# Attention values with both halves of V in one stationary tile, softmax sums on GpSimd, and a new early order of GpSimd

## The chip, the cores and the metric

The kernel runs on one core of a Trainium2 chip. The metric is the device time of one execution in microseconds (us), lower is better. The engines are TensorE (PE; its weight loads are PEld), VectorE (DVE), ScalarE (ACT), GpSimd (POOL) and SyncE (SP), which issues most DMAs. Each runs its own queue in order; they meet at semaphores.

## The reference, cut to what matters

One layer of a diffusion backbone over 1024 latent tokens and 256 context tokens, width 1024: a token mixer (eight-head latent attention, a multi-scale pooling group and a convolution group, then one output projection), and a mixture of 32 experts with a shared one. The change lies in the attention and in what is computed beside it:

```python
s_nope = jnp.einsum('bqhd,bkhd->bhqk', qn_b, kn_all)
s_rope = jnp.concatenate([
    jnp.einsum('bqhr,bkr->bhqk', qr0_b, kr_ctx),
    jnp.einsum('bqhr,bkr->bhqk', qrr_b, kr_lat)], axis=-1)
p = jax.nn.softmax((s_nope + s_rope).astype(jnp.float32) * ATTN_SCALE, axis=-1)
return jnp.einsum('bhqk,bkhd->bqhd', p.astype(v_all.dtype), v_all)
```

Eight heads, 1024 queries, 1280 keys, value width 64, everything in float32. Beside it run the pooling mixer (means over windows of 2, 4, 8 and 16 tokens less the token itself) and the convolution (31 taps over 256 channels, layer norm, SiLU, a 256x256 projection).

## The kernel before

**Stages.** Stage 1 (to about 262 us of the trace) normalises the tokens, sums the modulation vectors from a large weight matrix in 24 pieces (`sum_piece` on VectorE, letter "s", for the last 16), projects to q, kv, pooling and convolution columns and prepares the first head. Stage 2 is attention (262 to 637). Stage 3 is output projection, router and experts.

**A pass.** `PASSES` = 16: head g // 2, query half g % 2 (512 queries). A pass has `NT` = 10 steps, one for each tile of 128 keys; `STEPS` = 160. In step s TensorE computes the scores transposed (keys by queries, `scores`, L1366 to L1368, into bank 2 or 3), one part of the row maxima of the next pass (`row_pass`, in steps 0, 1, 3, 5 and 7), the small work of the step's slots (`slot`: q, k and rotated q of the next head, the shift, the sums and their inverses, pooling and convolution pieces), and then the value products of step s - 2 (`values`, `LAG` = 2).

**Rounded halves.** Products at high precision are made of rounded (fp32r) parts: a number is a high half, rounded, plus a low half, the difference. Scores are k_hi q_hi + k_lo q_hi + k_hi q_lo. Values are v_hi p_hi + v_lo p_hi (L1382, L1383) + v_hi p_lo (L1385). A value tile is 128 columns wide: 64 of V, and 64 that are 1 in `V_hi` and 0 in `V_lo`, so that rows 64 to 127 of the output bank hold the softmax sums.

**ScalarE in step s:** `exp` (L1521) into a ring of three `prob` buffers, then the rounding cast `prob_hi` (L1523), then copies of the slots. After the last value product of a pass, `keep_sums` (L1528) copies the sum rows out, the slot "sum" turns them, VectorE takes reciprocals, the slot "inv" spreads them, and `keep_output` (L1788, VectorE) multiplies the output bank by them.

**VectorE in step s:** low half of the probabilities of step s - 1 (`low_half`, L1778) in six key tiles of ten, the row maximum (`keep_max`, L1766 and L1769, a reduction over 1024 columns of PSUM), `keep_output`, splits of the next head (L1664, L1671, L1756), convolution taps (`tap`, L1645, 62 of them, both operands in SBUF) evenly until step 66, slot copies, and the convolution's statistics and norm (L1819, L1826). `TAP_END`, `CONV_Y`, `CONV_NORM`, `CONV_YT`, `CONV_SILU` and `CONV_PW` name the steps.

**GpSimd:** the pooling sums (L1913 to L1927), the rotary step of a head (`rope_q`, L1894 and L1878 to L1883), memsets (`presets` among them), and in attention the low half (L1942) of key tiles 1, 3, 6 and 8 (`POOL_LO`). Before attention it does both pooling halves, then `rope_q(0)`, then the memsets. `FILL` and `FILL_LAST` say how many "s" and taps ("t") VectorE does behind which copy in stage 1; `first` does one tap behind each group of first-head copies from the third on.

## Time and profile before

| | us |
|---|---|
| device time, median of 3 runs | 1539.93 (1538.16 to 1542.34) |
| the profiled execution, device time | 1543.88 |
| its span, first to last instruction | 1541.9 |
| TensorE busy | 1394.8 |
| VectorE busy | 871.6 |
| ScalarE busy | 532.3 |
| GpSimd busy | 469.6 |

All rows are of that one profiled execution. Times within it count from its first instruction. A view of groups gives for each line, engine and shape the count, the busy time, the mean duration in ns, and the idle time of the engine just before with what ended it ("<-"). A view by stage gives busy time of each engine in a stretch with the number of instructions, and the granted TensorE clock as a share of full speed. TensorE's instructions overlap one another, so that their durations add up to more than the time that passes.

### The profile page before, as it was taken

To read this page: it belongs to the slowest core of one execution; us is meant where nothing else is said; L and a number is where in the kernel's file an instruction comes from. 1 tells how busy PE (TensorE), PEld (TensorE's weight loads), DVE (VectorE), ACT (ScalarE), POOL (GpSimd) and SP (SyncE) were. 2 spreads that over 40 slices of the span, in tenths; PEclk is the share of its full clock that TensorE was granted. 3 is DMA by queue.
4 is the path that set the end of the run, shared out by engine and by line. 5 is a ranking of instruction groups with operands and counts; after the bars stand their busy time and mean duration, and the time that the engine had idled before them with its cause. 6 is when DMAs were issued, how large, how long until landed. Compare 5 with 4: busy or idle time off the path is not lost.

```text
span 1541.9 us, 22695 instructions
## 1 busy us (share of the span) xinstructions
PE 1394.8 (90%) x7589; PEld 1037.7 (67%) x7590; DVE 871.6 (57%) x1635; ACT 532.3 (35%) x1017; POOL 469.6 (30%) x586
## 2 busy tenths in 40 slices
PE   4999984999989999999999899899999999999950
PEld 1545542776766777544434688898988989989950
DVE  5258774979775566245428545545455454554446
ACT  0300233766667677412120133222332222232212
POOL 1000256433322232143500132333333333333327
PEclk9999996999999999999999999999999999999985
DMA  9824320000000100511061799959699798885453
GB/s 322 288 83 136 110 86 0 1 1 1 1 0 8 55 33 23 190 56 41 28 214 51 262 330 346 311 110 325 161 347 286 217 293 233 259 246 107 95 143 157
DMA packets 133221, 229.49 MB, mean 149 GB/s; under 512 B 6285, under 2 KB 100870, under 8 KB 133126
## 3 DMA queue, kind: packets, MB, share of 16 engines
q1 hardware_dynamic: 117302, 170.67, 31.8%
q0 software_dynamic: 15872, 58.20, 16.0%
q8 instruction: 28, 0.46, 0.1%
q14 instruction: 19, 0.16, 0.0%
HBM read 187.96 MB, written 42.47 MB: 149 GB/s over the span
## 4 chain that ended last, share of the span: by engine, by line
PE 52%; DMA 22%; DVE 11%; POOL 5%; issue 4%; ACT 3%; DVEq 1%; SPq 1%; POOLq 0%; ACTq 0%
DMA acc_rows<-arena,id_out 20%; PE psum L700 9%; PE psum L591 6%; PE psum L711 4%; PE psum L1189 4%; PE psum L615 4%; PE psum L1206 3%; PE psum L1382 2%; PE psum L1366 2%; PE psum L1385 2%; PE psum L1342 2%; PE psum L1367 2%; PE psum L1368 2%; DVE arena L1645 2%; DVE arena L972 2%
## 5 line engine op out<-in xcount | busy, mean ns | idle before, releaser
L700 PEld LDWEIGHTS psum<-arena 128*128 128x128 f32 x2560 | 292.0, 193 | 13.6 <-issue 9.7
L700 PE MATMUL psum<-arena 128*128 128x128 f32 x2560 | 295.2, 276 | 5.6 <-issue 3.7
L972 DVE SCALAR_TENSOR_TENSOR arena<-psum,w_now,gates 128x512 f32<-128x512 f32 x108 | 76.1, 747 | 189.8 <-DMA acc_rows<-arena,id_out 170.1
L711 PE MATMUL psum<-parts 128*128 128x512 f32 x648 | 163.6, 402 | 15.1 <-DVE parts L965 14.9
L763 ACT ACTIVATE arena<-psum 128x128 f32<-128x128 f32 x108 | 30.0, 277 | 350.8 <-PE psum L700 350.8
L711 PEld LDWEIGHTS psum<-parts 128*128 128x128 f32 x648 | 118.7, 190 | 42.2 <-DVE parts L965 19.4
L1521 ACT ACTIVATE arena<-psum 128x512 f32<-128x512 f32 x160 | 95.5, 597 | 86.5 <-PE psum L1368 82.7
L1053 POOL DMA_INDIRECT acc_rows<-arena,id_out x54 | 107.3, 1988 | 27.3 <-issue 27.3
L1942 POOL TENSOR_TENSOR prob_parts<-arena,prob_parts 128x512 fp32r<-128x512 f32 x43 | 58.9, 1371 | 177.7 <-ACT prob_parts L1523 177.6
L591 PE MATMUL psum<-arena 128*128 128x512 f32 x256 | 111.1, 592 | 1.5 <-DVE arena L1788 1.5
L700 PEld LDWEIGHTS psum<-arena,arena_b 128*128 128x128 f32 x896 | 101.6, 192 | 3.3 <-issue 2.4
L700 PE MATMUL psum<-arena,arena_b 128*128 128x128 f32 x896 | 102.6, 275 | 1.0 <-issue 1.0
L743 ACT ACTIVATE arena<-psum,mod 128x128 f32<-128x128 f32 x220 | 82.7, 456 | 58.4 <-PE psum L681 58.4
L1769 DVE TENSOR_REDUCE top<-psum 128x1 f32<-128x1024 f32 x64 | 78.0, 1220 | 18.1 <-PE psum L1342 17.8
L591 PEld LDWEIGHTS psum<-arena 128*128 128x128 f32 x256 | 48.1, 190 | 59.6 <-issue 59.6
L1189 PE MATMUL psum<-arena_b 128*128 128x512 f32 x192 | 84.9, 602 | 0.0
L961 DVE TENSOR_TENSOR arena<-psum,arena 128x128 f32<-128x128 f32 x108 | 31.0, 287 | 91.6 <-ACT arena L763 91.6
L1645 DVE SCALAR_TENSOR_TENSOR arena<-arena,col 128x1024 f32<-128x1024 f32 x60 | 81.1, 1356 | 0.3
L938 DVE TENSOR_SCALAR arena<-psum,mod 128x128 f32<-128x128 f32 x220 | 75.0, 405 | 1.7 <-PE psum L681 1.7
L1366 PE MATMUL psum<-parts 97*128 97x512 f32 x160 | 67.1, 420 | 1.8 <-ACT parts L1436 1.1
L1385 PE MATMUL psum<-prob_parts,parts 128*128 128x512 f32 x160 | 64.1, 400 | 4.8 <-DVE prob_parts L1778 4.6
L1523 ACT CAST prob_parts<-arena 128x512 fp32r<-128x512 f32 x107 | 66.4, 620 | 3.4
(287 smaller groups left out, 2366.6 us busy)
## 6 DMA issues: line engine op xcount, KB each, us to landing
arena<-in_exp_wg SPq DMA_DIRECT2D x24, 1024.0 KB, 8.9
arena<-in_exp_wu SPq DMA_DIRECT2D x24, 1024.0 KB, 12.4
arena<-in_exp_wd SPq DMA_DIRECT2D x24, 1024.0 KB, 15.6
arena<-in_ada_w SPq DMA_DIRECT2D x19, 1024.0 KB, 5.2
arena_b<-in_exp_wg SPq DMA_DIRECT2D x8, 1024.0 KB, 8.5
arena_b<-in_exp_wu SPq DMA_DIRECT2D x8, 1024.0 KB, 12.1
arena_b<-in_exp_wd SPq DMA_DIRECT2D x8, 1024.0 KB, 15.4
arena_b<-in_ada_w SPq DMA_DIRECT2D x5, 1024.0 KB, 12.6
```

Source lines behind the costliest of these rows:

```text
L591: mm = nc.tensor.matmul(bank(b0 + h), mixT[:, k, i * P:(i + 1) * P], wout[:, k, HALVES[h]], start=k == 0, stop=k == KD - 1)
L700: mm = nc.tensor.matmul(bank(f, P, m * P), w[:, k, f * P:(f + 1) * P], xeT[:, k, :], start=k == 0, stop=k == KD - 1)
L711: mm = nc.tensor.matmul(bank(4 + h), a[:, k, :], w[:, k, HALVES[h]], start=k == 0 and term == 0, stop=k == 1 and term == 2)
L743: ins = nc.scalar.activation(xeT[:, k, :], bank(3, P, (k - 4) * P), ACT.Identity, bias=mod2[:, 0, k:k + 1], scale=mod2[:, 1, k:k + 1])
L972: ins = stt(ye[:, HALVES[h]], bank(4 + h), w_now[:, 0:1], gates[:, 1, HALVES[h]], ALU.mult, ALU.mult)
L1053: nc.gpsimd.indirect_dma_start(out=acc_dram, out_offset=bass.IndirectOffsetOnAxis(ap=id_out[:, 0:1], axis=0), in_=ye, in_offset=None, comp ...
L1189: mm = nc.tensor.matmul(o, win[:, k, a:a + P], hT[:, k, CTX + 512 * n:CTX + 512 * (n + 1)], start=k == 0, stop=k == KD - 1)
L1366: nc.tensor.matmul(o, k_hi, q_hi, start=True, stop=False)
L1385: nc.tensor.matmul(o, v_hi, prob_lo[s % RING], start=False, stop=t == NT - 1).then_inc(values_done, 1)
L1521: nc.scalar.activation(prob[s % RING], bank(BANK_S[s % 2]), ACT.Exp, scale=SCALE).then_inc(probs_ready, 1)
L1645: ins = nc.vector.scalar_tensor_tensor(yconv[:, j, :], u, w, yconv[:, j, :], ALU.mult, ALU.add)
L1769: nc.vector.tensor_reduce(top[:, g % 2, u:u + 1], psum[:, a:a + SEQ], AX.X, ALU.max).then_inc(row_max, 1)
```

## The change

Four things change together.

1. The value tile `VV` holds v_hi in columns 0 to 63 and v_lo in 64 to 127. A key tile takes two products, `VV` p_hi and `VV` p_lo; rows 0 to 63 and 64 to 127 of the bank are two parts of the output. `keep_rest` (ScalarE) copies the lower part out and `join_output` (VectorE) adds the upper one. `keep_output` then multiplies SBUF by SBUF. The memsets of ones and zeros in V go.
2. Softmax sums: GpSimd adds up the ten `prob` tiles of a pass (`add_up`, nine adds of 128x512 float32 from SBUF to SBUF), and a product with a column of ones in the "sum" slot adds over the keys. `exp` waits, besides the value product, for the add that read the buffer. GpSimd makes no low halves any more: VectorE makes all ten of a pass, into two buffers, and waits for the value product two steps back.
3. Placement: 35 taps instead of 29 are done before attention, the other 27 spread until step 126 instead of 66, and the convolution's later parts move from steps 70 to 94 to steps 130 to 152. Modulation pieces are summed earlier in stage 1. The output weights' chunks 5 to 7 are loaded behind the convolution's last product. The shared expert's loads wait for the last "sum" slot.
4. GpSimd's order ahead of attention: pooling half 0 (as soon as its two column blocks are there), `rope_q(0)`, the memsets, pooling half 1, then the sums.

The core of the diff:

```diff
-FILL = {("ca", 0, 1): "sstttt", ("ca", 1, 0): "sstttt", ("ca", 1, 1): "sstt",
-        ("gate", 0, 0): "s", ("gate", 0, 1): "t", ("gate", 0, 2): "s", ("gate", 0, 3): "tt",
-        ("gate", 1, 0): "s", ("gate", 1, 1): "tt", ("gate", 1, 2): "s", ("gate", 1, 3): "t",
-        ("qkv", NT - 1): "stst"}
-FILL_LAST = "ststss"
+FILL = {("ca", 0, 0): "ss", ("ca", 0, 1): "sstttt", ("ca", 1, 0): "sstttt", ("ca", 1, 1): "ttttt",
+        ("gate", 0, 0): "s", ("gate", 0, 1): "st", ("gate", 0, 2): "s", ("gate", 0, 3): "st",
+        ("gate", 1, 0): "s", ("gate", 1, 1): "st", ("gate", 1, 2): "s", ("gate", 1, 3): "st",
+        ("qkv", NT - 1): "ttt"}
+FILL_LAST = "ststtt"
...
-TAP_END = 66
-POOL_LO = (1, 3, 6, 8)
+TAP_END = 126
...
-CONV_Y = (70, 71, 73, 74)
-CONV_NORM = (77, 78)
-CONV_YT = (80, 81, 82, 83)
-CONV_SILU = 85
-CONV_PW = (90, 91, 93, 94)
+CONV_Y = (130, 131, 133, 134)
+CONV_NORM = (138, 139)
+CONV_YT = (141, 142, 143, 145)
+CONV_SILU = 146
+CONV_PW = (148, 150, 151, 152)
...
-        V_hi, V_lo = ([part(O_LO + NT * P * (2 * n + m), NT * P, NT) for n in range(2)] for m in range(2))
+        VV = [part(O_LO + NT * P * n, NT * P, NT) for n in range(2)]
...
-        prob_lo = [rounded["prob_parts"][:, 512 * n:512 * (n + 1)] for n in range(RING)]
-        prob_hi = [rounded["prob_parts"][:, 512 * n:512 * (n + 1)] for n in (3, 4)] + [part(O_FREE, 512)]
-        sums = cut(O_FREE + 512, 512)
+        prob_lo = [part(O_LO + 2 * NT * P + 512 * n, 512) for n in range(2)]
+        prob_hi = [part(O_LO + 2 * NT * P + 512 * n, 512) for n in (2, 3)] + [part(O_FREE, 512)]
+        rest = cut(O_LO + 2 * NT * P + 2048, 512)
+        total = [cut(OD + 512 * n, 512) for n in (3, 4)]
+        inv_rows = cut(O_FREE + 512, 512)
+        ones2 = sb("ones2", [P, 2])
...
+            when_filled(("q", HEADS - 2, 3))
+            wout_chunks(sp, 0, 2)
+            when_filled(("kn", HEADS - 1, 2))
+            wout_chunks(sp, 2, 5)
             when_filled(("yT", 1, 1))
             sp.dma_start(pw, conv_pw.rearrange("(k p) f -> p k f", p=P)).then_inc(pw_in, 16)
             when_filled(("pw", 1, 1))
-            when_filled(("q", HEADS - 2, 3))
-            wout_chunks(sp, 0, 2)
-            wout_chunks(sp, 6, 8)
-            when_filled(("kn", HEADS - 1, 2))
-            wout_chunks(sp, 2, 6)
+            wout_chunks(sp, 5, 8)
...
+            when_filled(("sum", PASSES - 1))
             for dst, src in ((wg[0], sh_wg), (wu[0], sh_wu), (wd[0], sh_wd)):
...
-                    pe.wait_ge(sums_kept, name[1] + 1)
+                    pe.wait_ge(summed_up, (NT - 1) * (name[1] + 1))
                     for u in range(4):
-                        mm = nc.tensor.transpose(o[:, u * ROPE:(u + 1) * ROPE], sums[VD:VD + ROPE, u * P:(u + 1) * P],
-                                                 ident[VD:VD + ROPE, VD:VD + ROPE])
+                        mm = nc.tensor.matmul(o[:, 2 * u:2 * u + 2], total[name[1] % 2][:, u * P:(u + 1) * P], ones2[:, :],
+                                              start=True, stop=True)
...
-                    pe.wait_ge(O_kept, g - 1)
+                    pe.wait_ge(O_joined, g - 1)
                 pe.wait_ge(high_ready, s + 1)
...
-                v_hi, v_lo = V_hi[h % 2][:, t, :], V_lo[h % 2][:, t, :]
-                nc.tensor.matmul(o, v_hi, prob_hi[s % RING], start=t == 0, stop=False)
-                nc.tensor.matmul(o, v_lo, prob_hi[s % RING], start=False, stop=False)
-                low_made(pe, s)
-                nc.tensor.matmul(o, v_hi, prob_lo[s % RING], start=False, stop=t == NT - 1).then_inc(values_done, 1)
+                v = VV[h % 2][:, t, :]
+                nc.tensor.matmul(o, v, prob_hi[s % RING], start=t == 0, stop=False)
+                pe.wait_ge(low_ready, s + 1)
+                nc.tensor.matmul(o, v, prob_lo[s % 2], start=False, stop=t == NT - 1).then_inc(values_done, 1)
...
                     act.wait_ge(values_done, s - RING + 1)
+                    old = s - RING
+                    act.wait_ge(summed_up, (NT - 1) * (old // NT) + max(old % NT, 1))
...
+                nc.scalar.copy(rest[0:VD, :], bank(BANK_O[g % 2])[VD:P, :]).then_inc(rest_kept, 1)
...
             for before in range(NT + 1):
                 first(before)
-                if before >= 2:
-                    tap()
+                tap()
...
+                dve.wait_ge(high_ready, s + 1)
+                if s >= 2:
+                    dve.wait_ge(values_done, s - 1)
+                nc.vector.tensor_tensor(prob_lo[s % 2], prob[s % RING], prob_hi[s % RING].bitcast(F32), ALU.subtract)\
+                    .then_inc(low_ready, 1)
+
+            def join_output(g):
+
+                dve.wait_ge(rest_kept, g + 1)
+                nc.vector.tensor_tensor(rest[0:VD, :], bank(BANK_O[g % 2])[0:VD, :], rest[0:VD, :], ALU.add).then_inc(O_joined, 1)
...
+            for m in range(2):
+                job_emptied(pool, ("pool", 0, m))
+            pooling(0)
             rope_q(0)
...
+            nc.gpsimd.memset(ones2[:, :], 1.0).then_inc(presets, 1)
+            pool.wait_ge(presets, 1)
+            for m in range(2):
+                job_emptied(pool, ("pool", 1, m))
+            pooling(1)
+
+            def add_up(s):
+
+                g, t = s // NT, s % NT
+                pool.wait_ge(probs_ready, s + 1)
+                n = (NT - 1) * g + t - 1
+                if t == 1:
+                    if g >= 2:
+                        slot_filled(pool, ("sum", g - 2))
+                    nc.gpsimd.tensor_tensor(total[g % 2], prob[(s - 1) % RING], prob[s % RING], ALU.add).then_inc(summed_up, 1)
+                else:
+                    pool.wait_ge(summed_up, n)
+                    nc.gpsimd.tensor_tensor(total[g % 2], total[g % 2], prob[s % RING], ALU.add).then_inc(summed_up, 1)
```

## Rows read from the trace of the kernel before

**Rows 1.** The page: span and busy time of each engine.
```profile
span 1541.9 us, 22695 instructions
PE 1394.8 (90%) x7589; PEld 1037.7 (67%) x7590; DVE 871.6 (57%) x1635; ACT 532.3 (35%) x1017; POOL 469.6 (30%) x586
```

**Rows 2.** Busy time by stage: ahead of attention, passes 1, 2, 3, 11, 15, all passes.
```profile
core 0: us, PE busy (x) PEld busy (x) DVE busy (x) ACT busy (x) POOL busy (x), PEclk, DMA share, GB/s
...
232.00:262.40 30.40, 10.99 (x30) 5.46 (x30) 14.95 (x15) 9.14 (x12) 23.04 (x19) 0.68 0.00 0
285.80:305.90 20.10, 19.20 (x94) 14.79 (x93) 18.40 (x22) 15.73 (x27) 6.76 (x5) 1.00 0.00 1
305.90:333.00 27.10, 27.10 (x131) 20.60 (x130) 20.36 (x26) 18.43 (x33) 10.37 (x12) 1.00 0.00 1
333.00:356.60 23.60, 21.14 (x98) 15.64 (x98) 21.45 (x24) 16.04 (x27) 5.98 (x4) 1.00 0.00 1
...
540.00:559.30 19.30, 18.92 (x93) 14.88 (x92) 12.60 (x17) 15.73 (x27) 4.88 (x4) 1.00 0.00 1
...
619.60:636.60 17.00, 16.83 (x75) 12.87 (x74) 5.76 (x9) 14.26 (x24) 5.61 (x6) 1.00 0.08 31
262.40:636.60 374.20, 358.65 (x1626) 264.54 (x1626) 260.58 (x341) 265.37 (x440) 118.98 (x116) 0.98 0.04 14
```

**Rows 3.** Timeline of TensorE in pass 11: start, length, line.
```profile
554.02 0.39 PE L1367 MATMUL psum<-parts 97*128 97x512 f32 x1
554.24 0.39 PE L1368 MATMUL psum<-parts 97*128 97x512 f32 x1
```

**Rows 4.** Groups by line and shape, 262 to 637 us (attention), costliest first.
```profile
L1769 DVE TENSOR_REDUCE top<-psum 128x1 f32<-128x1024 f32 x60 | 73.2, 1220 | 17.9 <-PE psum L1342 17.8
...
L1942 POOL TENSOR_TENSOR prob_parts<-arena,prob_parts 128x512 fp32r<-128x512 f32 x43 | 58.9, 1371 | 177.7 <-ACT prob_parts L1523 177.6
...
L1778 DVE TENSOR_TENSOR prob_parts<-arena,prob_parts 128x512 fp32r<-128x512 f32 x64 | 46.3, 724 | 24.2 <-ACT prob_parts L1523 24.1
L1645 DVE SCALAR_TENSOR_TENSOR arena<-arena,col 128x1024 f32<-128x1024 f32 x33 | 44.3, 1342 | 0.0
...
L1664 DVE TENSOR_TENSOR parts<-psum,parts 96x512 fp32r<-96x512 f32 x28 | 19.2, 685 | 27.9 <-ACT parts L1420 27.9
...
L1819 DVE BATCH_NORM_STATS2 stats<-arena 128x6 f32<-128x256 f32 x8 | 3.4, 422 | 0.1
...
L1562 ACT ACTIVATE arena<-arena 128x2048 f32<-128x2048 f32 x1 | 1.9, 1916 | 0.0
```

**Rows 5.** The same low halves by length: ns min/median/max, first and last start.
```profile
L1778 DVE TENSOR_TENSOR prob_parts<-arena,prob_parts x64: 652/685/1779, 266.1 to 635.4; 128x512 fp32r<-128x512 f32 x64
L1942 POOL TENSOR_TENSOR prob_parts<-arena,prob_parts x43: 1262/1287/2975, 267.6 to 630.9; 128x512 fp32r<-128x512 f32 x43
```

**Rows 6.** Timeline at two meetings of VectorE and GpSimd (tap, low half).
```profile
300.43 2.98 POOL L1942 TENSOR_TENSOR prob_parts<-arena,prob_parts 128x512 fp32r<-128x512 f32 x1 [4.28 <-ACT prob_parts L1523]
...
301.58 0.68 DVE L1778 TENSOR_TENSOR prob_parts<-arena,prob_parts 128x512 fp32r<-128x512 f32 x1
...
349.80 1.74 POOL L1942 TENSOR_TENSOR prob_parts<-arena,prob_parts 128x512 fp32r<-128x512 f32 x1 [4.83 <-ACT prob_parts L1523]
...
350.31 1.78 DVE L1778 TENSOR_TENSOR prob_parts<-arena,parts 128x512 fp32r<-128x512 f32 x1
```

**Rows 7.** Timeline ahead of attention: idle time before, and what ended it, in brackets.
```profile
198.28 0.84 PE L1169 MATMUL psum<-arena 128*128 128x2 f32 x4 [3.17 <-DVE arena L1625]
...
208.33 1.92 POOL L1913 TENSOR_TENSOR arena<-arena 128x1039 f32<-128x1039 f32 x1 [23.10 <-ACT arena L1480]
...
221.70 0.48 ACT L1442 COPY arena<-psum 128x384 f32<-128x384 f32 x1 [0.71 <-PE psum L1263]
...
245.30 1.06 PE L1273 MATMUL psum<-cst,arena 128*96 128x128 f32 x4 [13.33 <-POOL arena L1883]
...
250.25 3.67 DVE L1645 SCALAR_TENSOR_TENSOR arena<-arena,col 128x1024 f32<-128x1024 f32 x3
```

More of the change, by code:

```diff
@@ L239, in build @@
         OC = OB + LB
-        def layer(dt, spans):
-            found, end = [], 0
-            with ExitStack() as held:
-                for name, at, n in sorted(spans, key=lambda span: span[1]):
-                    if at > end:
-                        held.enter_context(nc.sbuf_tensor("below_" + name, [P, at - end], dt))
-                    found.append((name, held.enter_context(nc.sbuf_tensor(name, [P, n], dt))))
-                    end = at + n
-            return dict(found)
-        rounded = layer(F32R, [("prob_parts", OD, 2560)])
         arena = sb("arena", [P, OB])
@@ L443, in kept_high @@
             eng.wait_ge(split_high, split_no[name])
-        def low_made(eng, s):
-            g, t = s // NT, s % NT
-            mine = sum(1 for v in POOL_LO if v <= t)
-            if t in POOL_LO:
-                eng.wait_ge(low_pool, g * len(POOL_LO) + mine)
-            else:
-                eng.wait_ge(low_dve, g * (NT - len(POOL_LO)) + t + 1 - mine)
         def job_emptied(eng, name):
@@ L1432, in evac @@
                         act.wait_ge(O_kept, name[1])
-                    ins = nc.scalar.copy(sums[0:VD, :], o[0:VD, :])
+                    ins = nc.scalar.copy(inv_rows[0:VD, :], o[0:VD, :])
                 elif kind == "shift":
@@ L1523, in exp, with keep_rest @@
                 nc.scalar.copy(prob_hi[s % RING], prob[s % RING]).then_inc(high_ready, 1)
-            def keep_sums(g):
+            def keep_rest(g):
                 act.wait_ge(values_done, NT * (g + 1))
-                nc.scalar.copy(sums[VD:VD + ROPE, :], bank(BANK_O[g % 2])[VD:VD + ROPE, :]).then_inc(sums_kept, 1)
+                if g >= 1:
+                    act.wait_ge(O_kept, g)
+                nc.scalar.copy(rest[0:VD, :], bank(BANK_O[g % 2])[VD:P, :]).then_inc(rest_kept, 1)
             def value_half(h):
@@ L1788, in keep_output @@
                 nc.vector.tensor_tensor(mixT[VD * (h % 2):VD * (h % 2 + 1), h // 2, 512 * half:512 * (half + 1)],
-                                        o[0:VD, :], sums[0:VD, :], ALU.mult).then_inc(O_kept, 1)
+                                        rest[0:VD, :], inv_rows[0:VD, :], ALU.mult).then_inc(O_kept, 1)
             for u in range(-1, 4):
@@ L1800, in _ @@
                     keep_max(g + 1, MAX_AT[t])
+                if t == LAG + 1 and g >= 1:
+                    join_output(g - 1)
                 if t == INV_AT + 1 and g >= 1:
@@ L1900, in slot_filled, with pooling @@
                 eng.wait_ge(filled[b], n)
-            for j in range(2):
-                for m in range(2):
-                    job_emptied(pool, ("pool", j, m))
             W = SEQ + 2 * PPAD
-            for j in range(2):
+            def pooling(j):
                 src, width = upool[:, j, :], W
```

39 lines of the change are left out of this document (12 added, 27 removed).

## The prediction

> **What bounds the kernel now.** I read the busy table of the page first, then busy time by stage, then the single matmuls, then the groups of the attention stage, and last the timeline ahead of it. TensorE is busy 90% of the span [rows 1]. But its rows overlap: in pass 11 the third score product starts 0.22 us after the second, while each is shown as 0.39 long [rows 3]. So a 128x512 product of rounded halves costs about 0.23 of TensorE, not the 0.39 to 0.40 of its row, and that is what a removed product gives back where TensorE sets the pace.
>
> A pass is one head and one half of the queries: ten steps, one per key tile. The sixteen passes take 374.2 us [rows 2]. Three kinds of pass are to be seen there. Pass 11 (19.3) has no convolution taps and pass 2 (27.1) has the q projections; in both TensorE is busy nearly all the time. Pass 3 (23.6) has taps, and there VectorE is busy 21.45 and TensorE waits. Pass 1 (20.1) lies between: 18.40 of VectorE. So VectorE already sets some passes and is within 2 to 3 us of setting the others.
>
> Ahead of attention lies a hole: from 232 to 262.4 TensorE is busy 10.99 of 30.4 at a granted clock of 0.68, and GpSimd 23.04 [rows 2]. GpSimd waits 23.1 us for the last pooling columns, then does both pooling halves, and only then the rotary step for head 0, for which TensorE waits 13.33 us. The q columns that the rotary step needs were copied out by 222.2 [rows 7].
>
> **The change, part by part.**
>
> *GpSimd's early order.* Pooling half 0 starts when its own two column blocks are out, at about 188 instead of 208.3, and so is done near 201; the rotary step then starts when q is copied out. The 13.3 us hole goes. What comes last next is VectorE: its taps, five row maxima and the shift. Eleven taps instead of nine stand between the first head's copies, but two of them lie in idle time of VectorE before 224.
>
> *Sum order of the modulation pieces.* TensorE waited 3.17 us for a piece (the row at 198.28) [rows 7]. All pieces but two are now added up before the pooling columns, so that wait goes, and with it, by my estimate, some 1.5 of slower products behind it. Together 5, bounded by 3.2 and 5. Total early gain 13.3 + 5 = 18.3. Against it: pooling half 1 now comes after the presets, from about 229 to 250, beside taps. With GpSimd at work on SBUF a tap there is stretched, with a memset on GpSimd it isn't (three taps in 3.67 at 250.25) [rows 7]. I take 2.5 for stretched taps and pieces. Net early: -16, bounds -11 (GpSimd's pooling half 1 also holds up the first sums, and exp number 4 waits for the first of them) and -20.
>
> *TensorE in attention.* One product of three on the value side goes: 160 x 0.23 = 37 us, if TensorE set every pass. By its rows as printed (about 0.40) it would be 64; the spacing excludes that.
>
> *VectorE in attention.* Its demand in a full pass, by [rows 4, 5]: low halves, ten instead of six, at the median 0.685 (the mean 0.724 holds some waiting) = 6.8; row maxima 5 x 1.22 + 0.16 = 6.3; the output product 0.7 and the new join of the two halves 0.7 (PSUM and SBUF in, like the 0.685 of a low half of q); reciprocal 0.2; splits of the next head 3.2 in even passes and 2.2 in odd ones. That is 17.9 and 16.9. Taps: 62 less 35 that are now done early, over 126 steps, 2.1 a pass x 1.27 (between 1.22, three of them in 3.67 [rows 7], and the mean of 1.34) = 2.7. So 20.6 and 19.6 (pass 3 and 5 have 1.5 more for the pooling copies). TensorE's floor: pass 11 19.3 - 2.3 = 17.0; pass 2 27.1 - 2.3 = 24.8. ScalarE's demand is as before, 15.7 in pass 11 (its row in [rows 2]). So VectorE takes over as the bound in all passes but those with q, before any collision.
>
> *GpSimd's sums and the shared port.* 144 adds of two SBUF operands, nine a pass, for which no row exists. The nearest is the low half on GpSimd, the same kind with the same size: 1.29 median, 1.37 mean [rows 4, 5]. Collisions: at 350.31 a low half on VectorE begins while GpSimd's is running until 351.54, and takes 1.78, ending 0.55 after it. At 300.43 GpSimd's takes 2.98, ending 1.15 after a low half of VectorE at 301.58 that followed a tap [rows 6]. One waits for the other whole; an add and a low half together use 1.7 us. Operations that read PSUM don't show it: row maxima are 1.220 whatever GpSimd does, and q's low halves 0.685 [rows 4]. This is a bound by itself: a step with six products and nothing else took TensorE 6 x 0.23 = 1.4 us, and can't now be under 1.7.
> The Trainium skill (SBUF - State Buffer, section "SBUF: two separate sides") says the same as a rule: the shared pair is an exclusive lock, and a VectorE instruction with two SBUF inputs contends with a GpSimd instruction that reads SBUF. By the rule alone each low half that begins during an add waits for its end; that is the mechanism priced next.
>
> The new add starts when exp is done, the low half one cast later: on time, each meets the other. If VectorE lags, the phase is arbitrary. A pass has 13 to 14 VectorE operations with two SBUF inputs (ten low halves, output product, two taps, half a value split). GpSimd is at it 9 x 1.29 plus 1.6 for the rotary step = 13.2 us of some 24, so 0.55 of them meet it and wait half of 1.29: 13.6 x 0.55 x 0.55 = 4.1. I walked through pass 11 by these rules and found 5; the low count before (64 GpSimd operations stretched VectorE by 0.04 x 96 + 0.07 x 33 = 6 us, 0.1 each) would make 9 x 0.1 = 0.9. I take 4.0 and keep 0.9 and 5.5 as bounds. Behind the waiting low half stand the row maximum, whose bank TensorE needs, and the value product, which TensorE does in order.
>
> *Sum of the attention stage.* Pass = VectorE's demand + 4.0 + 0.5 of slack (pass 3 today: 21.45 busy, 23.6 long; pass 1: 18.40 and 20.1). Passes 1, 7, 9, 11: 4 x 24.0 = 96. Passes 4 and 8: 2 x 25.0 = 50. Passes 3, 5: 2 x 25.5 = 51. Passes 2, 6, 10: floor 24.8, VectorE 25.0, both near: 26.8 x 3 = 80.4. Pass 0: 25 (GpSimd late). Pass 12: 24 (few taps). Pass 13 takes the convolution's y copies, statistics and norm: 16.9 + 2.8 (four copies at 0.69) + 3.4 + 1.5 (eight small aggregates, estimated) + 3.4 (the norm, estimated as long as the statistics over the same columns) = 28.0, + 4.5 = 32. Pass 14 has no splits (14.7 + 4.5 = 19.2), but SiLU, 1.9 with a table load either side, stands between its exps: 23.5. Pass 15: ten steps at 1.7 and a tail of 3.5 = 20.5; it took 17.0 [rows 2, 4]. Sum 402.4, against 374.2: +28.
>
> *The rest.* The output weights 5 to 7 now come at step 152, eight steps ahead of need; the last column sum no longer waits for ScalarE: below 1 us, taken as nothing. If those weights came late they would cost up to 5. The shared expert's loads wait for the last sum product, where they stood anyway behind the row loads.
>
> Sum against the profiled execution: span 1541.9 [rows 1] + 2.0 around it = 1543.9; -16 + 28 = +12 gives 1556. That execution is 4.0 above the median of the runs, 1539.9, so I forecast 1552.
>
> **Rivals.**
> *A. Forecast:* VectorE becomes the bound and meets GpSimd's adds. Slower by 3 to 25 us, with 3 to 5 us of waiting a pass.
> *B. Few collisions* (the other sign): adds slip under the PSUM reading row maxima, as most of the 64 do today. With 0.9 to 2 a pass the eleven passes set by VectorE are 2 to 3.1 shorter, -22 to -34, attention -6 to +6; with the early gain 1518 to 1534. It turns against A when the wait a pass is under about 2.9.
> *C. TensorE bound as before,* with VectorE absorbing it all: -37 - 16 gives 1487. Against it stands the demand of 19.6 over 17.0.
> *D. More loss:* TensorE, idle a quarter of each pass, is granted a lower clock, as behind the hole ahead of attention (0.68) [rows 2], or the early gain is eaten by pooling half 1 standing ahead of the first adds. Five us of early gain lost and 5.5 of waiting a pass, +16: 1573.
>
> **How the numbers follow.** Chances: A 0.54 (of which 0.10 falls within 0.3% of before), B 0.26 (0.03 within), C 0.05, D 0.15. A measurement can tell 0.3%, 4.6 us. Faster 0.28, same 0.13, slower 0.59. The likeliest is A at 1552. The range takes in B and nearly all of D: 1518 to 1574; A's own is 1542 to 1565.
>
> **What would show each step.** Right, if in the changed profile the wait for the rotary step is gone and the first score product starts near 246; if low halves have a mean near 1.0 us with two humps (0.68 and 1.2), adds a mean of 1.4 to 1.6; if TensorE waits for low halves in every pass, and odd passes with taps last near 24; if VectorE is over 90% busy in passes 1 to 13. Wrong, if low halves stay at 0.72, or if the odd passes come out near 20 (B) or 17 (C); or if the granted clock falls within the passes (D).

## The result and the profile after

The changed kernel takes 1581.28 us (median of four runs, 1578.69 to 1583.41), the kernel before, measured beside it, 1539.05. The ratio is 1.027, with a 95% interval of 1.0244 to 1.0296: slower by 42 us, where I had forecast slower by 12. The profiled spans differ by 34.6 us, because the profiled execution of the kernel before was 4.0 above its median and that of the changed kernel 2.6 below. Most of the reading below is of the attention stage, from the first score product to the last value product of the profiled execution.

The page's busy table, which answers to [rows 1]:

```profile
span 1576.5 us, 22963 instructions
PE 1398.4 (89%) x7493; PEld 1030.9 (65%) x7494; DVE 985.0 (62%) x1715; ACT 532.3 (34%) x1017; POOL 623.6 (40%) x663
```

VectorE has 113 us more and GpSimd 154. Busy time by stage of the changed kernel, against [rows 2]: passes 1, 3, 11, 14, 15, then the whole attention stage, then all behind it.

```profile
core 0: us, PE busy (x) PEld busy (x) DVE busy (x) ACT busy (x) POOL busy (x), PEclk, DMA share, GB/s
...
266.00:291.00 25.00, 19.92 (x87) 14.24 (x86) 23.59 (x26) 16.39 (x27) 20.55 (x11) 0.92 0.00 1
319.90:351.00 31.10, 23.34 (x91) 15.73 (x91) 26.87 (x27) 16.44 (x28) 19.15 (x12) 0.89 0.00 1
541.20:568.40 27.20, 21.95 (x87) 16.02 (x87) 24.27 (x27) 15.21 (x25) 15.80 (x9) 0.85 0.00 1
618.90:649.40 30.50, 23.39 (x99) 16.80 (x98) 21.77 (x28) 21.37 (x31) 13.17 (x10) 0.89 0.03 9
649.40:673.20 23.80, 20.63 (x80) 13.64 (x81) 19.04 (x20) 13.98 (x24) 14.43 (x11) 0.99 0.35 129
241.10:673.20 432.10, 364.50 (x1528) 257.47 (x1529) 361.32 (x414) 264.84 (x440) 281.77 (x201) 0.91 0.04 14
673.20:1576.50 903.30, 822.64 (x5215) 662.97 (x5215) 453.34 (x1022) 218.86 (x476) 291.43 (x413) 0.96 0.67 203
```

So the account is: the first score product comes at 241.1 instead of 262.4, -21.3; the stage is 432.1 long instead of 374.2, +57.9; the rest is 903.3 against 1541.9 - 636.6 = 905.3, -2.0. Together +34.6. VectorE is busy 361.3 of 432.1 us, 100.7 more than before [rows 2], and the granted clock of the stage is 0.91 instead of 0.98.

The groups by line of the same stage, costliest first, against [rows 4]:

```profile
L1942 POOL TENSOR_TENSOR arena<-arena 128x512 f32<-128x512 f32 x128 | 217.4, 1699 | 116.1 <-ACT arena L1504 107.1
L1759 DVE TENSOR_TENSOR parts<-arena,parts 128x512 fp32r<-128x512 f32 x160 | 158.1, 996 | 21.3 <-PE psum L1366 10.7 <-ACT parts L1506 10.1
...
L1749 DVE TENSOR_REDUCE top<-psum 128x1 f32<-128x1024 f32 x60 | 72.9, 1215 | 8.4 <-PE psum L1324 8.3
L1366 PE MATMUL psum<-parts 128*128 128x512 f32 x160 | 71.0, 444 | 34.9 <-DVE parts L1759 34.7
...
L1774 DVE TENSOR_TENSOR arena<-arena_b 64x512 f32<-64x512 f32 x15 | 21.7, 1444 | 0.2
```

L1759 is the low half, 996 ns on average instead of 724 [rows 4]; L1942 is GpSimd's add of a probability tile. The row maximum (L1749), which reads PSUM, stays at 1215 ns, and the output product (L1774), now with both inputs in SBUF, is at 1444. The second value product (L1366) waits 34.7 us in all for the low half. The view of low halves by length gives their spread (min/median/max), and the timeline shows where the long ones come from:

```profile
L1759 DVE TENSOR_TENSOR parts<-arena,parts x160: 650/692/1794, 244.8 to 671.8; 128x512 fp32r<-128x512 f32 x160
```

```profile
554.11 3.30 POOL L1942 TENSOR_TENSOR arena<-arena 128x512 f32<-128x512 f32 x2
554.48 1.78 DVE L1759 TENSOR_TENSOR parts<-arena,parts 128x512 fp32r<-128x512 f32 x1
...
556.28 1.68 DVE L1759 TENSOR_TENSOR parts<-arena,parts 128x512 fp32r<-128x512 f32 x1
...
556.65 0.40 PE L1348 MATMUL psum<-parts 97*128 97x512 f32 x1
...
556.88 0.40 PE L1349 MATMUL psum<-parts 97*128 97x512 f32 x1
...
558.01 0.50 PE L1366 MATMUL psum<-parts 128*128 128x512 f32 x1 [0.27 <-DVE parts L1759]
```

Two low halves in a row take 1.78 and 1.68 us beside two adds, and TensorE takes up its value product when the second ends. This is the meeting of [rows 6]. Of the 160 low halves 65 are longer than 0.8 us, four a pass, and each of the 65 overlaps an operation of GpSimd that isn't a memset; in the kernel without adds below, 4 of 160 are.

Ahead of attention the timeline of GpSimd shows the new order, which answers to [rows 7]:

```profile
196.23 2.59 POOL L1913 TENSOR_TENSOR arena<-arena 128x1024 f32<-128x1024 f32 x1
215.45 0.61 POOL L1883 COPY arena<-arena 128x512 f32<-128x512 f32 x1 [16.63 <-ACT arena L1423]
...
241.10 0.79 PE L1348 MATMUL psum<-parts 97*128 97x512 f32 x1 [1.11 <-ACT parts L1417]
...
246.52 2.35 POOL L1913 TENSOR_TENSOR arena<-arena 128x1024 f32<-128x1024 f32 x1
248.83 1.28 POOL L1939 TENSOR_TENSOR arena<-arena 128x512 f32<-128x512 f32 x1
```

Pooling half 0 is done at 198.8; the rotary step starts when q is copied out, and TensorE doesn't wait for it. Pooling half 1 ends at 248.9 and the first sum stands right behind it.

### The profile page after: what moved, and what is told of

It is laid out like the page before. It is cut to its first block, busy times and chain, and to the rows that moved or that the text cites. A ratio compares the mean times of both kernels' runs of the same rounds, so it can differ in the third digit from the quotient of the medians.

```text
span 1576.5 us, 22963 instructions
## 1 busy us (share of the span) xinstructions
PE 1398.4 (89%) x7493; PEld 1030.9 (65%) x7494; DVE 985.0 (62%) x1715; ACT 532.3 (34%) x1017; POOL 623.6 (40%) x663
## 3 DMA queue, kind: packets, MB, share of 16 engines
q1 hardware_dynamic: 117302, 170.67, 31.1%
## 4 chain that ended last, share of the span: by engine, by line
PE 51%; DMA 19%; DVE 15%; issue 6%; POOL 4%; ACT 3%; DVEq 1%; SPq 1%; POOLq 0%; ACTq 0%
DMA acc_rows<-arena,id_out 18%; PE psum L682 10%; PE psum L573 6%; PE psum L693 5%; PE psum L597 4%; PE psum L1171 3%; DVE parts L1759 3%; PE psum L1188 3%; PE psum L1324 2%; PE psum L1366 2%; PE psum L1364 2%; DVE arena L1626 2%; DVE top L1749 2%; PE psum L1348 2%; PE psum L1350 1%
## 5 line engine op out<-in xcount | busy, mean ns | idle before, releaser
L1942 POOL TENSOR_TENSOR arena<-arena 128x512 f32<-128x512 f32 x128 | 217.4, 1699 | 116.1 <-ACT arena L1504 107.1
L693 PE MATMUL psum<-parts 128*128 128x512 f32 x648 | 162.0, 399 | 11.3 <-DVE parts L947 11.3
L1759 DVE TENSOR_TENSOR parts<-arena,parts 128x512 fp32r<-128x512 f32 x160 | 158.1, 996 | 21.3 <-PE psum L1366 10.7
L1035 POOL DMA_INDIRECT acc_rows<-arena,id_out x54 | 107.3, 1987 | 27.2 <-issue 27.2
L1366 PE MATMUL psum<-parts 128*128 128x512 f32 x160 | 71.0, 444 | 34.9 <-DVE parts L1759 34.7
L1506 ACT CAST parts<-arena 128x512 fp32r<-128x512 f32 x160 | 99.2, 620 | 5.1
L1749 DVE TENSOR_REDUCE top<-psum 128x1 f32<-128x1024 f32 x64 | 77.7, 1216 | 8.9 <-PE psum L1324 8.7
L1364 PE MATMUL psum<-parts 128*128 128x512 f32 x160 | 79.8, 499 | 0.0
```

What stands on the lines that cost most here:

```text
L693: mm = nc.tensor.matmul(bank(4 + h), a[:, k, :], w[:, k, HALVES[h]], start=k == 0 and term == 0, stop=k == 1 and term == 2)
L1035: nc.gpsimd.indirect_dma_start(out=acc_dram, out_offset=bass.IndirectOffsetOnAxis(ap=id_out[:, 0:1], axis=0), in_=ye, in_offset=None, comp ...
L1364: nc.tensor.matmul(o, v, prob_hi[s % RING], start=t == 0, stop=False)
L1366: nc.tensor.matmul(o, v, prob_lo[s % 2], start=False, stop=t == NT - 1).then_inc(values_done, 1)
L1506: nc.scalar.copy(prob_hi[s % RING], prob[s % RING]).then_inc(high_ready, 1)
L1749: nc.vector.tensor_reduce(top[:, g % 2, u:u + 1], psum[:, a:a + SEQ], AX.X, ALU.max).then_inc(row_max, 1)
```

## The experiments

Stages are read from one profiled execution of each kernel. Theory 1 was that of the prediction: VectorE became the bound, and its meetings with GpSimd's adds are what it lost. The rivals: the early part or the placement of the convolution is to blame; TensorE loses its clock because it does less; a missing buffer couples the engines.

**The parts by themselves.** First the early part (GpSimd's order, the order of the modulation pieces, taps), then with the new placement, then the value part alone. The core of the first, on the kernel before:

```diff
-                if before >= 2:
-                    tap()
+                tap()
...
+            for m in range(2):
+                job_emptied(pool, ("pool", 0, m))
+            pooling(0)
             rope_q(0)
...
+            pool.wait_ge(presets, 1)
+            for m in range(2):
+                job_emptied(pool, ("pool", 1, m))
+            pooling(1)
```

(and the new `FILL` tables).

> The kernel before with the early part of the change alone: GpSimd's order ahead of attention, the new fill (modulation pieces earlier, 35 taps instead of 29 before attention) and one tap behind every group of first-head copies; value products, low halves, sums and the convolution's steps as before. In the changed kernel attention began at 241.1 us instead of 262.4. Theory 1 (early and attention parts are independent): attention begins near 241 to 243 and keeps its 374 us, less 3 to 5 for six taps fewer: time 1513 to 1520. Theory 2 (pooling half 1, now behind the presets, meets the taps and low halves of the first passes and gives the gain back): passes 0 and 1 longer by 5 us or more, time above 1524.

1519.95 us, ratio 0.9867 (0.9848 to 0.9885). Attention starts at 243.3 and takes 373.9.

```diff
-TAP_END = 66
+TAP_END = 126
...
-CONV_Y = (70, 71, 73, 74)
+CONV_Y = (130, 131, 133, 134)
```

(the same for the other convolution steps, with the loads of output weights as in the change).

> As e_early, and the convolution placed as in the changed kernel: the 27 taps over 126 steps instead of 66, y copies from step 130, norm at 138, SiLU at 146, its products to 152, output weights loaded behind. Theory 1 (placement costs nothing by itself): passes 1 to 6 lose their VectorE stalls (passes 3 and 5 took 23.5 where pass 11 took 19.3), passes 7 to 9 fall to 19 to 23, passes 13 to 15 grow by 20 together: time equal to e_early within 5 us, or up to 8 faster. Theory 2 (the tail is a bad place: in passes 14 and 15 nothing hides the SiLU and the projection): 5 us or more slower than e_early. It decides how much of the 30 us that the forecast missed lies in passes 13 to 15.

1518.05 us, ratio 0.9865 (0.9843 to 0.9888); stage 369.0. Passes 7 and 9 last 19.4 and 19.3, passes 13 and 14 25.9 and 25.8: the convolution's work moved there, and the stage is 5 us shorter than with the old placement.

The value part alone is the change with the early part and the placement put back:

```diff
-TAP_END = 126
+TAP_END = 66
...
+            for j in range(2):
+                for m in range(2):
+                    job_emptied(pool, ("pool", j, m))
```

> The kernel before with the value part of the change alone: both halves of V in one stationary tile, two products a key tile, VectorE making all ten low halves, GpSimd adding up the sums; GpSimd's early order, the fill, the taps to step 66 and the convolution at steps 70 to 94 as before. Theory 1 (VectorE and GpSimd exclude one another on operations with two SBUF inputs, four us a pass, and VectorE's demand does the rest): attention 425 to 445 us, time 1590 to 1610, so that early part (-21) and value part (+60) add up to the measured +42. Theory 2 (the placement of the convolution made the attention long, not the values): time 1550 to 1570.

1604.57 us, ratio 1.0428 (1.0403 to 1.0454); stage 434.8. The parts add up: 1604.6 less the 20 of the early part is 1584.6, and the change took 1581.3. The whole loss lies in the value part.

Then the early part taken apart: GpSimd's order alone (the same moved lines as in the first run), with the old tables.

```diff
-            pool.wait_ge(pdif_ready, 2)
+            pool.wait_ge(pdif_ready, 1)
```

> The kernel before with GpSimd's order ahead of attention alone (pooling half 0, rotary step, memsets, pooling half 1), the fill and the taps as before. It parts the 19 to 21 us of the early gain: the wait of 13.3 us for the rotary step should go here, the wait of 3.2 us for a modulation piece and the slower products behind it should stay. Theory 1 (the parts add): attention begins at 246 to 250 us, time 1524 to 1529. Theory 2 (without the new fill VectorE's pieces, now beside pooling half 0, are stretched and hold the pooling columns up): attention begins after 252.

1535.82 us, ratio 0.9965 (0.9947 to 0.9982); attention starts at 255.6, 12.3 later than with the whole early part. The timelines show where that went; the last line is a piece of the kernel before, undisturbed:

```profile
196.77 1.01 PE L1169 MATMUL psum<-arena 128*128 128x2 f32 x4 [3.23 <-DVE arena L1625]
203.83 1.01 PE L1169 MATMUL psum<-arena 128*128 128x2 f32 x4 [6.05 <-DVE arena L1625]
...
190.76 5.95 DVE L1625 SCALAR_TENSOR_TENSOR arena<-arena,sc 128x256 f32<-128x256 f32 x7
...
203.76 3.61 DVE L1625 SCALAR_TENSOR_TENSOR arena<-arena,sc 128x256 f32<-128x256 f32 x7
```

The modulation pieces, whose operations read SBUF twice, now lie beside pooling half 0: the seven last operations of a piece take 5.95 us instead of 3.61, and TensorE waits 9.3 us for pieces. With the whole early part it doesn't wait for them at all, and in the kernel before it waited 3.2 [rows 7]. Behind the waits its products are slower too. The granted clock is 0.76 here and 1.00 in the same work with the whole early part:

```profile
189.00:217.00 28.00, 18.71 (x59) 10.30 (x58) 23.82 (x39) 1.84 (x3) 11.45 (x6) 0.76 0.22 75
...
176.00:205.00 29.00, 27.43 (x101) 14.94 (x99) 25.34 (x40) 3.73 (x6) 19.10 (x14) 1.00 0.00 1
```

So 9.3 of the 12.3 us are waits, and the rest is mostly the slower products behind them, less a wait of 1.6 for VectorE that only the other kernel has. The order brings the start of attention forward by 6.8 us by itself and by 19 with the pieces out of its way.

**What in the value part costs.** The adds cut to 8 columns:

```diff
-                    nc.gpsimd.tensor_tensor(total[g % 2], total[g % 2], prob[s % RING], ALU.add).then_inc(summed_up, 1)
+                    nc.gpsimd.tensor_tensor(total[g % 2][:, 0:8], total[g % 2][:, 0:8], prob[s % RING][:, 0:8], ALU.add).then_inc(summed_up, 1)
```

> The changed kernel with GpSimd's adds cut to 8 of 512 columns (it leaves out the other columns of the softmax sums); every wait stays. Theory 1 (adds collide with low halves and lag behind exp): low halves fall from a mean of 983 ns to under 720, VectorE's busy time in attention by 50 to 65 us, the stage from 432 to 375 to 390 us, time 1525 to 1540. Theory 2 (VectorE's own demand and the single step of slack are what costs, collisions are hidden in it): stage above 405, time above 1553.

The stage takes 360.7 instead of 432.1, less even than theory 1 had. By stage and by group:

```profile
241.30:602.00 360.70, 333.69 (x1529) 240.60 (x1530) 293.30 (x414) 263.32 (x441) 120.09 (x201) 0.98 0.04 15
```

```profile
L1759 DVE TENSOR_TENSOR parts<-arena,parts 128x512 fp32r<-128x512 f32 x160 | 109.5, 690 | 21.0 <-ACT parts L1506 15.5 <-PE psum L1366 5.0
```

(The router sees other numbers, so of this kernel and of the three below that leave the sums out only the stage compares.) Then GpSimd held nearly as long as by an undisturbed add, by two memsets of 128x512 in place of each add; they write SBUF and read nothing. (For the spare buffer here, and for the buffers added further below, the staging rows of stage 1 share other memory, and one early load waits for them.)

```diff
-                    nc.gpsimd.tensor_tensor(total[g % 2], total[g % 2], prob[s % RING], ALU.add).then_inc(summed_up, 1)
+                    nc.gpsimd.memset(total[g % 2], 10.0)
+                    nc.gpsimd.memset(spare[:, :], 10.0).then_inc(summed_up, 1)
```

> The changed kernel with each of GpSimd's adds replaced by two memsets of 128x512 (it leaves out the softmax sums; a constant stands in their place): GpSimd is held about 1.1 us a key tile, with the same waits on both sides, but reads no SBUF. Only the attention stretch is to be compared, since the router sees other numbers. Cut adds gave 360.7 us for it, whole adds 432.1. Theory 1 (the exclusion of the two engines on SBUF operands costs all of it): low halves under 720 ns, stage 360 to 370. Theory 2 (GpSimd's length itself, by exp waiting for the buffer that GpSimd has yet to read, costs a good part): low halves under 720 ns too, but stage 385 or more.

The stage takes 363.0. By stage and by group:

```profile
243.90:606.90 363.00, 335.61 (x1529) 242.16 (x1529) 292.80 (x414) 262.87 (x440) 184.48 (x345) 0.98 0.04 15
```

```profile
L1761 DVE TENSOR_TENSOR parts<-arena,parts 128x512 fp32r<-128x512 f32 x160 | 108.0, 680 | 21.1 <-ACT parts L1508 11.8 <-PE psum L1368 8.7
...
L1948 POOL MEMSET spare<- 128x512 f32 x128 | 67.5, 527 | 0.0
L1947 POOL MEMSET arena<- 128x512 f32 x128 | 67.2, 525 | 144.3 <-ACT arena L1506 141.2
```

This is the run that settles the main cause. GpSimd is held 1.05 us a step, near an undisturbed add (1.26 at its shortest), the same semaphores join the engines, and the low halves stay at 680 ns. GpSimd held that long without reading costs 2.3 us over the cut adds; the other 69 come with adds that read SBUF while VectorE has two inputs in SBUF. The 0.2 us by which an undisturbed add is longer than the two memsets isn't parted from this. The Trainium skill (SBUF — State Buffer, section "SBUF: two separate sides") has the rule: a VectorE instruction with two SBUF inputs contends with a GpSimd instruction that reads SBUF, not with one that only writes it. The traces agree: low halves of 996 ns beside adds, 680 beside memsets.

**Is VectorE the bound, even without meetings?** On the kernel without adds, the low halves of four key tiles a pass cut to 8 columns:

```diff
+                w = 8 if s >= 2 and s % NT in (1, 3, 6, 8) else 512
+                nc.vector.tensor_tensor(prob_lo[s % 2][:, 0:w], prob[s % RING][:, 0:w], prob_hi[s % RING][:, 0:w].bitcast(F32),
```

> The kernel with adds cut to 8 columns, and VectorE's low halves of key tiles 1, 3, 6 and 8 cut to 8 columns too (it leaves out most of the sums and two fifths of the low halves). It takes 62 x 0.6 = 37 us off VectorE and nothing off TensorE. Only the attention stretch is to be compared: 360.7 us without this cut. Theory 1 (without adds VectorE is the bound, 315 us busy of 361): 335 to 347. Theory 2 (TensorE and the chain over exp and cast bound it): 355 or more.

```profile
243.30:596.40 353.10, 330.59 (x1529) 241.53 (x1529) 261.77 (x414) 262.80 (x440) 99.28 (x201) 0.98 0.04 15
```

Stage 353.1, between what the two theories gave. The durations of VectorE's instructions, summed, fall from 314.9 to 282.0, and of these 33 us only 7.6 show. So without the meetings VectorE's plain work is no firm bound: TensorE and the chain over exp stand close behind it.

**TensorE's clock.** The first score product issued twice gives TensorE its removed work back:

```diff
+                nc.tensor.matmul(o, k_hi, q_hi, start=True, stop=True)
                 nc.tensor.matmul(o, k_hi, q_hi, start=True, stop=False)
```

> The changed kernel with the first score product of every step done twice (the second overwrites the first): it puts back on TensorE the 0.23 us a step that the change took off, 37 us in all. Theory 1 (TensorE, idle between steps, is granted the low clock in stretches, 0.91 in the mean, and that costs some 30 us): the clock of the stage rises to 0.95 or more and the stage stays within 8 us of 432.1 or falls. Theory 2 (the clock hardly matters, VectorE and GpSimd's meetings set the pace and TensorE has room): clock 0.91 to 0.93, stage within 8 us of 432.1. Theory 3 (TensorE is nearly as critical as VectorE in many steps): stage 445 or more.

```profile
243.20:678.80 435.60, 386.20 (x1688) 282.05 (x1688) 358.15 (x414) 266.76 (x440) 283.18 (x201) 0.94 0.04 14
```

1586.12 us, ratio 1.0291 (1.0271 to 1.0311); the stage takes 435.6 at a granted clock of 0.94, between the clocks that theories 1 and 2 named. 160 products more, 37 us by the spacing of [rows 3], cost 3.5 us. TensorE's busy time grows by only 21.7 of the 37 (364.5 to 386.2), so by my estimate the higher clock gives some 15 us back to its products. TensorE has room for the rest. What the low clock costs the stage this run can't tell, since it added work and clock together.

**Buffers.** ScalarE's exp waits 12.6 us for adds, so four probability buffers instead of three:

```diff
+                if s >= 4:
+                    old = s - 4
...
+                nc.scalar.activation(prob[s % 4], bank(BANK_S[s % 2]), ACT.Exp, scale=SCALE).then_inc(probs_ready, 1)
```

> The changed kernel with four buffers of probabilities instead of three, so that exp waits for the add of four key tiles back (the staging rows of stage 1 move to make room). In the changed kernel ScalarE waited 12.6 us for adds. Theory 1 (lag of the adds behind exp holds the pipeline up): attention shorter by 10 to 25 us, time 1557 to 1571. Theory 2 (what costs is VectorE standing still behind adds, whatever the ring): within 4 us of the changed kernel, 1577 to 1585.

1579.63 us, ratio 1.0263 (1.023 to 1.0296). The stage is 427.7; exp's wait for adds falls from 12.6 to 1.2 and low halves grow to 1045 ns. Three buffers for low halves:

```diff
-                if s >= 2:
-                    dve.wait_ge(values_done, s - 1)
+                if s >= 3:
+                    dve.wait_ge(values_done, s - 2)
```

> The changed kernel with three buffers for low halves instead of two, so that VectorE no longer waits for the value product of two key tiles back, for which it stood 10.7 us in the changed kernel. VectorE is idle 49 us in the stage of 432. Theory 1 (this new wait makes VectorE's idle time, and TensorE in turn waits for the low half): attention shorter by 8 us or more. Theory 2 (it only moves: VectorE would wait for the cast instead): within 4 us of the changed kernel.

1582.18 us, ratio 1.0271 (1.0234 to 1.0309); stage 433.0. Neither wait mattered by more than 4.4 us of the stage.

**Phase.** The add waits for the low half of its own tile, so that these two never meet:

```diff
-                pool.wait_ge(probs_ready, s + 1)
+                pool.wait_ge(low_ready, s + 1)
```

> The changed kernel, but the add of a key tile waits for VectorE's low half of the same tile instead of for exp, so that the two can't meet. Theory 1 (the phase matters: each on-time low half runs into its own add): low halves fall from 983 ns to 750 to 850, attention shorter by 15 to 30 us, time 1550 to 1566. Theory 2 (the port is simply full, add 1.29 and low half 0.68 a step beside taps: what one spares another pays, and the later add now holds up exp three tiles on): time within 6 us of the changed kernel or longer, with ScalarE waiting longer for adds than the 12.6 us it did.

1570.03 us, ratio 1.0198 (1.0181 to 1.0216). Stage 417.0, low halves 854 ns, and exp now waits 65 us for adds. With the four buffers as well:

```diff
-                old = s - RING
+                old = s - 4
...
+                pool.wait_ge(low_ready, s + 1)
```

> As e_phase (an add waits for the low half of its own key tile), with four buffers of probabilities. In e_phase low halves fell to 854 ns and VectorE's busy time by 28 us, but ScalarE waited 65 us for adds and the stage was 417.0. Theory 1 (two costs in series, meeting and lag: the shifted add is paid back at exp): with the fourth buffer the wait of ScalarE falls under 20 us and the stage to 385 to 405. Theory 2 (the port between VectorE and GpSimd is full, a buffer only moves the wait): stage 410 to 420, low halves back near 1 us.

1564.31 us, ratio 1.0157 (1.0134 to 1.018); stage 410.4, as theory 2 had it, though the low halves don't come back near 1 us; exp's wait for adds is 2.0. Ordering takes away a third of the meetings' cost. The add then meets the next low half, the taps and the output product: these take 867, 1396 and 1257 ns on average, against 690, 1272 and 682 in the kernel without adds.

**Is a meeting worth its length?** On the kernel with memsets, 96 low halves are made twice, so that VectorE has as much work as with the meetings, but meets no add:

```diff
+                if s % NT < 6:
+                    then(nc.vector.tensor_tensor(prob_lo[s % 2], prob[s % RING], prob_hi[s % RING].bitcast(F32), ALU.subtract))
                 nc.vector.tensor_tensor(prob_lo[s % 2], prob[s % RING], prob_hi[s % RING].bitcast(F32), ALU.subtract)\
```

> The kernel with memsets in place of GpSimd's adds (it leaves out the softmax sums), and on VectorE the low half done twice in key tiles 0 to 5 of each pass: 96 x 0.7 = 67 us of plain work, as much as the meetings cost VectorE in the changed kernel (68), but none of it by meeting GpSimd. Only the attention stretch is to be compared: 363.0 us without the pad. Theory 1 (a microsecond on VectorE costs the stage a microsecond, and the lower clock comes with the idle TensorE): stage 415 to 435, clock 0.93 or less. Theory 2 (meetings cost more than their length, since they strike single steps, while plain work is taken up by the slack of VectorE, idle 49 us): stage 385 to 405, clock above 0.95.

The stage takes 402.8. By stage, and its waits (total, times, longest):

```profile
242.80:645.60 402.80, 351.56 (x1529) 249.56 (x1529) 358.91 (x510) 265.61 (x440) 189.87 (x345) 0.95 0.04 13
```

```profile
PE psum L1368 <- DVE parts L1763: 18.6, 22, 2.4
...
PE psum L1326 <- DVE top L1748: 7.8, 11, 1.5
```

VectorE is busy 358.9 here and 361.3 in the changed kernel, the same within 1%, and the changed kernel's stage is 29.3 us longer. Plain work of 66 us costs 40 (363.0 to 402.8); meetings that add 68 us (361.3 less the 293.3 of the kernel without adds) cost 71. The same two waits in the changed kernel:

```profile
PE psum L1366 <- DVE parts L1759: 34.7, 32, 2.8
...
PE psum L1324 <- DVE top L1746: 12.0, 9, 2.7
```

TensorE waits 20 us longer for VectorE in these two alone. What differs is how the 68 us lie: in waits of up to 1.1 us on single low halves, with GpSimd's own operations stretched too (the adds' mean 1.70 against 1.26 at their shortest), against 0.69 in six fixed steps of ten. The granted clock differs as well, 0.91 against 0.95, and with it TensorE's busy time for the same instructions, 364.5 against 351.6: 12.9 of the 29.3 us are longer busy time of TensorE, 16.4 longer idle time. Whether the slower products held the loop up or only filled waits isn't settled, so neither is how the 29 us divide between the uneven waits and the clock.

## Why the prediction was wrong

Right in direction and in the main cause, wrong in size: +42 us measured against +12, above the range's end of 1574.

- **Early part.** Forecast -16, bounds -11 and -20; measured -21.3. The rotary wait is gone as said, and the first score product came at 241.1 rather than near 246. The stretched work was charged to the wrong side: pooling half 1 behind the presets costs nothing that shows in the start of attention. What can cost is pooling half 0 beside the modulation pieces: the order without the new fill tables loses 12 us of the gain.
- **TensorE in attention.** The product of 0.23 us stands: in the timeline above the second score product starts 0.23 after the first, 0.40 long as both are shown. With the adds nearly free the stage is 360.7 against 369.0 with the old value part and the same placement, so of the 37 us at most 8 were to be had with this division of the work. Rival C was excluded for the right reason.
- **VectorE's demand.** My terms for the sixteen passes add up to some 314.5, from durations as they stand in the groups; it was 314.9 by the same addition in the kernel without adds. (The view by stage counts overlapping instructions once, hence its 293.3.) But that VectorE would be the bound in all passes but those with q "before any collision" was too strong: with a third of the low halves nearly gone only 7.6 us came back.
- **Collisions.** Forecast 4.0 us a pass; the same addition gives 383.3 with them and 314.9 without, 68.4 in all, 4.3 a pass. Low halves 996 ns against the "near 1.0" I named. The mean is right, its factors aren't: I had 7.5 meetings a pass (0.55 of 13.6) of 0.55 us; there are four long low halves a pass of 0.75 us each (160 x 0.306 over 65) and one output product of 0.76 (1444 against 682). "Half of 1.29" is 0.645 besides and not the 0.55 of the sum, which would have made 4.8. That 4.1 came out near 4.3 is luck. The adds were sized low: 1.66 on average over all 144 against 1.4 to 1.6. TensorE waited 32 times for a low half, but never in passes 0, 6, 8 and 12, where I had said every pass. Rival B falls with this; its upper end should have read 1530, not 1534 (1540 - 16 + 6).
- **The sum of the attention stage: the step that failed.** It came to 402.4 against 432.1, 29.7 short, and 21.8 of that lie in passes 1, 3, 4, 5, 7, 8, 9 and 11, to which "Pass = VectorE's demand + 4.0 + 0.5 of slack" was applied as it stands. The sums of the view by stage over these eight passes, first for the kernel without adds, then for the changed one, then for the run with plain work in place of the meetings:

```profile
sum 168.50, PE 153.03 PEld 110.17 DVE 150.82 ACT 126.36 POOL 59.72; mean PE 19.13 PEld 13.77 DVE 18.85 ACT 15.80 POOL 7.46
...
sum 218.80, PE 175.37 PEld 121.81 DVE 192.62 ACT 127.47 POOL 145.43; mean PE 21.92 PEld 15.23 DVE 24.08 ACT 15.93 POOL 18.18
...
sum 197.30, PE 167.11 PEld 116.78 DVE 183.34 ACT 128.29 POOL 81.62; mean PE 20.89 PEld 14.60 DVE 22.92 ACT 16.04 POOL 10.20
```

The forecast for the eight was 197, and 165 of it is demand and slack. These two terms were near right: without meetings the eight take 168.5. The term that failed is the 4.0: with the meetings a pass is 6.3 us longer (50.3 in eight). VectorE is busy 5.2 a pass longer (150.82 to 192.62), so the meetings are denser here than the 4.3 of the mean; and the pass grows by another 1.1 that is no work of VectorE. The term took a meeting for so much plain work, and plain work is cheaper: from 168.2 with memsets alone to 197.3, 29.1 for 33.2 us of VectorE, against 50.3 for 41.8. A delayed low half holds a value product, the score products behind it in TensorE's queue start late, exp and the row maximum with them; and TensorE is busy 22.3 us longer in the eight passes with the same work, at granted clocks of 0.85 to 0.94 where the kernel without adds has 1.00. Either can make the 1.1; the runs don't part them. The other eight passes took 213.3 against 205.4.
- **The stage as a whole hides this.** VectorE's idle time, by durations added, was 23.9 in the forecast (402.4 - 314.5 - 64) and is 48.8 in the changed kernel (432.1 - 383.3), but 45.8 of it is there without any meeting (360.7 - 314.9), some 40 of that outside the eight passes above. And that the run with plain work takes 402.8 in all, like the forecast, is partly luck: it starts from 363.0, where the forecast without its 64 us of meetings is 338.4, and its 66 us cost 40, while VectorE's idle time shrinks by 30 (48.7 to 18.7). The meetings left it as it was: 68 us cost 71. VectorE isn't over 90% busy in passes 1 to 13 either: 86% in pass 3, 89% in pass 11.
- **Slack.** The 0.5 doesn't follow from the rows it names: passes 1 and 3 of before leave 1.7 and 2.15 [rows 2]. It held by luck in the kernel without adds (0.7 a pass in the eight passes, by durations added), and not with the meetings (2.1).
- **Single passes.** Pass 13 took 26.1 against 32, pass 14 30.5 against 23.5, together 56.6 against 55.5: the work is right and its place one pass off. Passes 1 and 11 took 25.0 and 27.2 against 24.0, pass 3 31.1 against 25.5, pass 15 23.8 against 20.5.
- **Rival D** named the lower granted clock, and it came, 0.98 to 0.91. But D's 1573 was added up from lost early gain, which didn't come, and 5.5 us of waiting a pass, and had no price for the clock; the time is 8 us above it. I had no row for what a low clock costs inside the passes, nor for how a meeting's delay spreads.

The version that beats both kernels is the early part alone, with either placement: 1518 to 1520 us, 1.3% below before.

## What to carry to other kernels

When a change puts a GpSimd operation that reads SBUF into a loop in which VectorE has two SBUF inputs, count the meetings by length, in each pass by itself, and price them at no less than their length if the delayed result feeds another engine's queue. Idle time of VectorE doesn't take them up as it takes up plain work: here 68 us of meetings cost 71, where as much plain work cost 40. Taking work off the busiest engine is worth only what the next limit leaves, here 8 of 37 us. To tell the lock from mere length, put an operation of equal length that doesn't read SBUF in its place.

## What the hardware showed that I had not expected

- GpSimd suffers as VectorE does: its adds run from 1.26 us to a mean of 1.70 in the large group, while 59 of the low halves that overlap an operation of GpSimd stay under 0.8 us.
- A VectorE operation that reads one big tile and a column of scalars can wait as well. In the run with the early part alone one of 0.35 us takes 2.01 beside a pooling add of GpSimd, and ends 0.15 after it:

```profile
191.07 2.98 POOL L1909 TENSOR_TENSOR arena<-arena 64x1037 f32<-64x1037 f32 x1
...
192.19 2.01 DVE L1623 TENSOR_SCALAR arena<-arena,sc 128x256 f32<-128x256 f32 x1
```

- After a wait of 2.7 us for a row maximum in pass 8, before which products had started 0.23 apart, TensorE's products run at half pace. From the timeline of the changed kernel:

```profile
461.93 1.19 PE L1324 MATMUL psum<-parts 96*128 96x512 f32 x2 [2.68 <-DVE top L1746]
...
465.97 0.63 PE L1348 MATMUL psum<-parts 97*128 97x512 f32 x1
...
466.40 0.63 PE L1349 MATMUL psum<-parts 97*128 97x512 f32 x1
```

The spacing is 0.43 us instead of the 0.22 of [rows 3], and the granted clock from 461.9 to 467.6 is 0.50, the lower of the clock's two levels (1.2 against 2.4 GHz). The stage of the kernel before ran at 0.98 [rows 2]. So the lower clock of the changed stage goes with the waits that the meetings make; what it adds of its own isn't shown.
